# A hybrid attention and delta-rule block on one core: the streamed weight slots get 96 bytes more pitch

## The chip, the core and the metric

The program runs on one core of one Trainium2 chip. The metric is the device time of one execution in microseconds. The kernel before took 1091.93 us in the median of two runs (1091.35 and 1092.51).

## What is computed

Two layers of a transformer block over 256 tokens of width 1024, in float32:

```python
for l in range(DEPTH):                      # DEPTH = 2
    h = _rms_norm(x, norm_mix_pre[l])
    y = _hybrid_mixer(h, positions, w_in[l], ..., w_out[l], topk)   # sparse attention + gated delta rule
    x = x + _rms_norm(y, norm_mix_post[l])
    h = _rms_norm(x, norm_x_pre[l])
    mem_n = _rms_norm(mem, norm_mem[l])
    y = _memory_cross_attention(h, mem_n, w_xq[l], w_xkv[l], w_xo[l])
    x = x + _rms_norm(y, norm_x_post[l])
    h = _rms_norm(x, norm_ffn_pre[l])
    y = _swiglu(h, w_gu[l], w_down[l])      # FF_DIM = 2816
    x = x + _rms_norm(y, norm_ffn_post[l])
```

All weights (`w_in`, `w_out`, `w_xq`, `w_xkv`, `w_xo`, `w_gu`, `w_down`) are used once per layer. The mixer projects to queries, keys, values, index queries, the delta rule's inputs and two gates, picks 64 keys for each query, runs the delta rule in chunks and joins both paths by gates.

## The kernel before, in words

The weights are cut into 322 halves of 128 partitions by 1024 floats (4096 bytes on each partition, `HALF`), listed in the order of use in `ORDER`. Each half n goes through four steps on four engines:

1. SyncE waits until the half that held the raw slot has been used, and issues one DMA into raw slot n % 5 (line 470).
2. ScalarE waits for that DMA and writes a copy rounded to fp32r, the high part, into high slot n % 4 (line 412, in `highs`).
3. GpSimd, or VectorE for the halves that `vector_low` names, computes raw minus high, the low part, in place: the low slot n % 5 is the same memory as the raw slot (line 422, in `lows`).
4. TensorE waits for the low part (`weights_here`) and multiplies. A product of two float32 matrices is three fp32r matmuls: high by high, high by low and low by high (lines 525 to 527, in `product`; `pe.matmul(out, a, b)` loads a as the stationary operand and streams b as the moving one).

Three shapes of matmul make up nearly all of TensorE's work. In `wide_half` the weight slot is stationary and the activations `h_both` are streamed, 256 columns at a time, 24 matmuls for a half. In `wide_pair` (lines 554 and 555, the feed-forward gate and up products) the high slot is stationary against 512 columns and the low slot against 256, 16 matmuls for a half. In `tall` the activations are stationary and 512 columns of the weight slot are streamed, 12 matmuls for a half. Products without a weight slot stand beside them; one of these is the cross attention's scores, where `qx` is stationary and `kx_high` or `kx_low` is streamed.

Tensors are laid out by hand. `sb` puts each new tensor behind the last, rounded to 32 bytes, from byte 16512 on, on every partition alike. `raw` comes first, `high` second, and all others follow. The order of each engine's instructions is written out in the program; semaphores order the engines against each other.

The places of the slots, counted as the start address modulo 512 bytes: 16512 is 128 above a multiple of 512, and 4096 is a multiple of 512, so before the change all five raw and low slots and all four high slots start at place 128. So do `x`, `mem_feat`, `kx` and `vx`. Behind the constants the place is 480: `h_both`, `y`, `gates`, `conv`, `decay` and the rest, and with them the tensors that share their memory (`kx_high` in `y`, `qx_high` in `gates`, `y_high` in `region_b`, `pre_gain` in `gates`, `post_gain` in `region_c`), while `kx_low` lies in `kx` at place 128.

Of the kernel before, what the change touches and what calls it, by code (L numbers as in the profile page):

```python
# [17 lines left out]
F32R = mybir.dt.float32r  # L18
# [31 lines left out]
HALF = KT * P  # L50
# [22 lines left out]
ORDER = [(layer,) + key for layer in range(DEPTH) for key in stream_of(layer)]  # L73
FIRST_AT = [sum(key[0] < layer for key in ORDER) for layer in range(DEPTH + 1)]
RAWS, HIGHS = 5, 4
TOTAL = len(ORDER)
HALF_AT = {key: n for n, key in enumerate(ORDER)}

# [57 lines left out]
def program(nc, plan, x_in, mem_in, pos_in, weights, params, pre_gains, post_gains, consts, consts_b, m_dram, t_dram, out):  # L136
    with ExitStack() as ctx:
        top = [SBUF_START]

        def sb(name, cols, dt=F32, at=None, skip=0):  # L140

            start = top[0] if at is None else places[at.name] + 4 * skip
            t = nc.alloc_sbuf_tensor_at(f"sb_{name}", [P, cols], dt, offset=start, align_bytes=32)
            places[t.name] = start
            size = -(-cols * (2 if dt == BF16 else 4) // 32) * 32
            top[0] = max(top[0], start + size)
            assert top[0] <= SBUF_END, top[0]
            return t
# [7 lines left out]
            return ctx.enter_context(nc.semaphore(name))  # L156


        raw_t = sb("raw", RAWS * HALF)
        low_t = sb("low", RAWS * HALF, F32R, raw_t)  # L160
        high_t = sb("high", HIGHS * HALF, F32R)
        x_t = sb("x", TILES * D)
        mem_feat_t = sb("mem_feat", D * TILES)
        kx_t = sb("kx", D * TILES)
# [36 lines left out]
        pxt_high_t, pxt_low_t = sb("pxt_high", D * TILES, F32R, decay_t), sb("pxt_low", D * TILES, F32R, conv_t, D * TILES)  # L201
        psum = ctx.enter_context(nc.psum_tensor("psum", [P, 8, 512], F32))

        raw, high, low = (t[:, :].rearrange("p (r n) -> p r n", n=HALF) for t in (raw_t, high_t, low_t))
        x = x_t[:, :].rearrange("p (c d) -> p c d", c=TILES)
        feat = lambda t: t[:, 0:D * TILES].rearrange("p (k t) -> p k t", t=S)
        mem_feat, kx, y = feat(mem_feat_t), feat(kx_t), feat(y_t)
# [197 lines left out]
        def highs(act, done, upto):  # L405

            for n in range(done[0], min(upto, TOTAL)):
                act.wait_ge(raw_loaded[n % RAWS], 16 * (n // RAWS + 1))
# [6 lines left out]
        def lows(eng, done, upto, mine):  # L415


            for n in range(done[0], min(upto, TOTAL)):
                k = n % RAWS
# [37 lines left out]
        def _(sp):  # L457
# [8 lines left out]
            sp.dma_start(constb_t[:, :], consts_b).then_inc(masks_loaded, 16)  # L466
            for n in range(RAWS, TOTAL):

# [1925 lines left out]
def lay_out(inputs):  # L2394

    w = {k: np.asarray(v) for k, v in inputs.items()}
    stream = np.zeros((TOTAL, P, HALF), np.float32)

# [69 lines left out]
```

## Time and profile before

| | |
|---|---|
| two runs | 1091.35 and 1092.51 us, median 1091.93 us |
| profiled execution, first to last instruction (span) | 1091.1 us |
| profiled execution's own device time | not given apart; the runs lie 0.25 and 1.4 us above the span |
| TensorE matmul busy | 1079.2 us, 99% |
| TensorE weight load busy | 982.9 us, 90% |
| VectorE busy | 636.7 us, 58% |
| ScalarE busy | 565.8 us, 52% |
| GpSimd busy | 685.0 us, 63% |
| mean granted clock of TensorE | 0.999 of full speed |

Busy time of TensorE is the union of overlapping matmuls: one matmul of 256 columns is shown with some 283 ns from start to end, while the next starts some 120 ns behind it. The cost of a matmul in a stream is therefore read from the distance between two starts, not from its own duration. The other engines run one instruction at a time, and there the duration is the cost.

### The profile page before, as it was taken

Reading aid. Unit: us, or ns where it says so; the run is one execution under the profiler, and the core shown is the slowest. Engines: PE = TensorE matmul, PEld = TensorE weight load, DVE = VectorE, ACT = ScalarE, POOL = GpSimd, SP = SyncE. Lnnn points to the kernel's source line nnn. Section 1 sums busy time; section 2 is a strip of 40 time slices with the busy share of each in tenths; the row PEclk is TensorE's granted clock in tenths of the full one; section 3 lists DMA queues with packets and bytes.
Section 4 is the critical chain, followed back from the end, with each engine's and each line's share of the span. In section 5 each row is a group of like instructions: output and inputs, shape, how many; then the busy total and the mean of one; then the engine's idle time right before and its main releaser. Section 6 shows DMA issues by size and latency. Waiting matters only on the chain.

```text
span 1091.1 us, 19039 instructions
## 1 busy us (share of the span) xinstructions
PE 1079.2 (99%) x7650; PEld 982.9 (90%) x7650; DVE 636.7 (58%) x1144; ACT 565.8 (52%) x892; POOL 685.0 (63%) x359
## 2 busy tenths in 40 slices
PE   8999999999999999999999999999999999999997
PEld 7999999998898988888899999999988979888886
DVE  6788579355655652445558877793647545324454
ACT  7645854434656544444464567644346554444443
POOL 4886758627684447755477858685278544586442
PEclk9999999999999999999999999999999999999999
DMA  7544545624653655555555545556265355556553
GB/s 293 174 156 136 178 142 163 175 82 155 194 164 131 207 193 183 187 191 189 177 175 169 165 136 171 147 163 155 73 198 191 102 178 187 182 186 193 187 182 113
DMA packets 63335, 183.33 MB, mean 168 GB/s; under 512 B 18576, under 2 KB 19088, under 8 KB 63248
## 3 DMA queue, kind: packets, MB, share of 16 engines
q1 hardware_dynamic: 47936, 172.48, 48.9%
q10 hardware_dynamic: 15312, 9.64, 3.3%
q8 instruction: 61, 1.00, 0.4%
q14 instruction: 26, 0.21, 0.1%
HBM read 179.47 MB, written 2.62 MB: 167 GB/s over the span
## 4 chain that ended last, share of the span: by engine, by line
PE 94%; DVE 2%; DMA 2%; ACT 1%; issue 0%; POOL 0%; SPq 0%; DVEq 0%; POOLq 0%; ACTq 0%
PE psum L525 22%; PE psum L527 21%; PE psum L526 21%; PE psum L554 12%; PE psum L555 6%; DMA sb_raw<-weights 2%; PE psum L699 1%; PE psum L739 1%; PE psum L1128 1%; PE psum L919 1%; PE psum L912 1%; PE psum L794 1%; PE psum L629 1%; PE psum L722 1%; DVE sb_low L422 0%
## 5 line engine op out<-in xcount | busy, mean ns | idle before, releaser
L422 POOL TENSOR_TENSOR sb_low<-sb_raw,sb_high 128x1024 fp32r<-128x1024 f32 x257 | 626.5, 2453 | 313.6 <-ACT sb_high L412 299.4
L412 ACT ACTIVATE sb_high<-sb_raw 128x1024 fp32r<-128x1024 f32 x322 | 340.2, 1061 | 379.5 <-DMA sb_raw<-weights 344.5
L525 PE MATMUL psum<-sb_h_both,sb_high 128*128 128x256 f32 x1096 | 311.3, 284 | 0.4 <-DVE sb_ff L2353 0.4
L527 PE MATMUL psum<-sb_h_both,sb_low 128*128 128x256 f32 x1096 | 309.6, 283 | 0.0
L526 PE MATMUL psum<-sb_h_both,sb_high 128*128 128x256 f32 x1096 | 308.7, 282 | 0.0
L525 PEld LDWEIGHTS psum<-sb_h_both,sb_high 128*128 128x128 f32 x1096 | 207.0, 189 | 2.1 <-DVE sb_ff L2353 0.8
L526 PEld LDWEIGHTS psum<-sb_h_both,sb_high 128*128 128x128 f32 x1096 | 206.8, 189 | 0.1
L527 PEld LDWEIGHTS psum<-sb_h_both,sb_low 128*128 128x128 f32 x1096 | 205.6, 188 | 0.0
L554 PE MATMUL psum<-sb_h_both,sb_high 128*128 128x512 f32 x544 | 191.8, 394 | 0.0
L555 PE MATMUL psum<-sb_h_both,sb_low 128*128 128x256 f32 x544 | 152.1, 280 | 0.0
L422 DVE TENSOR_TENSOR sb_low<-sb_raw,sb_high 128x1024 fp32r<-128x1024 f32 x65 | 94.2, 1449 | 83.3 <-ACT sb_high L412 83.0
L554 PEld LDWEIGHTS psum<-sb_h_both,sb_high 128*128 128x128 f32 x544 | 102.1, 188 | 24.9 <-issue 0.2
L555 PEld LDWEIGHTS psum<-sb_h_both,sb_low 128*128 128x128 f32 x544 | 102.0, 188 | 0.6
L2047 DVE SCALAR_TENSOR_TENSOR sb_conv<-psum,sb_param,sb_conv 128x255 f32<-128x255 f32 (+1 forms) x144 | 58.0, 473 | 30.9 <-ACT sb_conv L1450 30.8
L525 PE MATMUL psum<-sb_high,sb_ff 128*128 128x512 f32 x176 | 69.8, 396 | 0.0
L527 PE MATMUL psum<-sb_high,sb_ff 128*128 128x512 f32 x176 | 69.7, 396 | 0.0
L526 PE MATMUL psum<-sb_low,sb_ff 128*128 128x512 f32 x176 | 69.7, 396 | 0.0
L2339 DVE TENSOR_REDUCE sb_y<-psum 128x512 f32<-128x1024 f32 x17 | 20.8, 1223 | 57.2 <-PE psum L555 57.2
L2346 DVE TENSOR_REDUCE sb_y<-psum 128x512 f32<-128x1024 f32 x17 | 20.8, 1224 | 37.5 <-PE psum L555 37.5
L527 PEld LDWEIGHTS psum<-sb_high,sb_ff 128*128 128x128 f32 x176 | 33.1, 188 | 8.1
L525 PEld LDWEIGHTS psum<-sb_high,sb_ff 128*128 128x128 f32 x176 | 33.1, 188 | 7.9
L526 PEld LDWEIGHTS psum<-sb_low,sb_ff 128*128 128x128 f32 x176 | 33.1, 188 | 7.2
(326 smaller groups left out, 1764.5 us busy)
## 6 DMA issues: line engine op xcount, KB each, us to landing
sb_raw<-weights SPq DMA_DIRECT2D x322, 512.0 KB, 3.5
sb_pre_gain<-pre_gains ACTq DMA_DIRECT2D x6, 512.0 KB, 4.7
sb_post_gain<-post_gains ACTq DMA_DIRECT2D x6, 512.0 KB, 4.8
sb_kx<-mem SPq DMA_DIRECT2D x2, 512.0 KB, 4.7
sb_x<-x SPq DMA_DIRECT2D x1, 1024.0 KB, 10.8
t_dram<-sb_sq ACTq DMA_DIRECT2D x4, 256.0 KB, 2.9
out<-sb_x SPq DMA_DIRECT2D x4, 256.0 KB, 2.1
m_dram<-sb_m ACTq DMA_DIRECT2D x8, 64.0 KB, 2.1
```

What stands on the lines that cost most here:

```text
L412: nc.scalar.activation(high[:, n % HIGHS, :], raw[:, n % RAWS, :], ACT.Copy).then_inc(high_ready, 1)
L422: eng.tensor_tensor(low[:, k, :], raw[:, k, :], high[:, n % HIGHS, :].bitcast(F32), ALU.subtract).then_inc(low_ready[k], 1)
L525: pe.matmul(out, a[0], b[0], start=start, stop=False, **kw)
L526: pe.matmul(out, a[0], b[1], start=False, stop=False, **kw)
L527: return pe.matmul(out, a[1], b[0], start=False, stop=stop, **kw)
L554: pe.matmul(o, w[0][:, k * P:(k + 1) * P], h_both[:, k, :, :], start=(k == 0), stop=False)
L555: mm = pe.matmul(o[:, 0:S], w[1][:, k * P:(k + 1) * P], h[0][:, k, :], start=False, stop=(k == KT - 1))
L629: tr = pe.transpose(o[:, k * P:(k + 1) * P], xn[:, c, b * P:(b + 1) * P], ident)
L699: mm = pe.matmul(o[:, i * P:(i + 1) * P], conv[:, hd, c * P:(c + 1) * P], conv[:, other + hd, c * P:(c + 1) * P], start=True, stop=True)
L2047: V.scalar_tensor_tensor(out=conv[:, blk, d:S], in0=bank(CONV_SLOTS[j])[:, b * S:(b + 1) * S - d], scalar=tap(3 - d, blk), in1=conv[:, blk ...
L2339: V.tensor_reduce(ff_sum["gate"], ff_pair("gate"), AX_X, ALU.add).then_inc(dve_ff.sem, dve_ff.mark(("sum", "gate", i)))
L2346: link(V.tensor_reduce(ff_sum["up"], ff_pair("up"), AX_X, ALU.add), dve_ff, ("sum", "up", i))
```

## The change

A slot now takes `SLOT` = 1024 + 24 floats, 4192 bytes, of which the first 4096 are used, in all three tensors. The views `raw`, `high` and `low` cut the 24 floats off, so that every instruction has the shape and the length of before.

```diff
 RAWS, HIGHS = 5, 4
+SLOT = HALF + 24
 TOTAL = len(ORDER)
-        raw_t = sb("raw", RAWS * HALF)
-        low_t = sb("low", RAWS * HALF, F32R, raw_t)
-        high_t = sb("high", HIGHS * HALF, F32R)
+        raw_t = sb("raw", RAWS * SLOT)
+        low_t = sb("low", RAWS * SLOT, F32R, raw_t)
+        high_t = sb("high", HIGHS * SLOT, F32R)
-        raw, high, low = (t[:, :].rearrange("p (r n) -> p r n", n=HALF) for t in (raw_t, high_t, low_t))
+        raw, high, low = (t[:, :].rearrange("p (r n) -> p r n", n=SLOT)[:, :, 0:HALF] for t in (raw_t, high_t, low_t))
```

The raw and low slots now start at places 128, 224, 320, 416 and 0, the high slots at 96, 192, 288 and 384. Slot n % 5 meets slot n % 4, so over 20 halves every pairing occurs. Nine slots of 96 bytes more also move everything behind them by 864 bytes: the tensors that were at place 128 are now at 480 (`x`, `kx`, `vx`), and those that were at 480 are now at 320 (`h_both`, `y`, `gates` and the rest). With the added line left out of the numbering, the order of instructions on each of the five engines is the same as before, with the same shapes and the same waits.

## Rows read from the trace of the kernel before

**Rows 1.** Page: busy us (share of span) by engine; TensorE clock in 40 slices.

```profile
PE 1079.2 (99%) x7650; PEld 982.9 (90%) x7650; DVE 636.7 (58%) x1144; ACT 565.8 (52%) x892; POOL 685.0 (63%) x359
...
PEclk9999999999999999999999999999999999999999
```

**Rows 2.** Page: the chain that ended last, share of the span by engine.

```profile
PE 94%; DVE 2%; DMA 2%; ACT 1%; issue 0%; POOL 0%; SPq 0%; DVEq 0%; POOLq 0%; ACTq 0%
```

**Rows 3.** Chain in order of time, all pieces on weight transfers over 0.56 us (start, us).

```profile
2.19 6.89 DMA sb_raw<-weights
...
20.66 3.44 DMA sb_raw<-weights
...
544.83 5.39 DMA sb_raw<-weights
...
889.89 3.46 DMA sb_raw<-weights
```

**Rows 4.** Timeline of TensorE, a wide stretch (start us, us, what); ten matmuls between.

```profile
139.79 0.28 PE L527 MATMUL psum<-sb_h_both,sb_low 128*128 128x256 f32 x1
...
141.10 0.28 PE L526 MATMUL psum<-sb_h_both,sb_high 128*128 128x256 f32 x1
```

**Rows 5.** Timeline of TensorE, cross attention scores; five matmuls between.

```profile
310.38 0.28 PE L525 MATMUL psum<-sb_kx_high,sb_qx_high 128*128 128x256 f32 x1
...
311.08 0.28 PE L525 MATMUL psum<-sb_kx_high,sb_qx_high 128*128 128x256 f32 x1
```

**Rows 6.** Timeline of TensorE, tall products; six matmuls between.

```profile
261.14 0.40 PE L525 MATMUL psum<-sb_high,sb_y_high 128*128 128x512 f32 x1
...
262.78 0.40 PE L526 MATMUL psum<-sb_low,sb_y_high 128*128 128x512 f32 x1
```

**Rows 7.** Groups by line and shape: count | busy us, mean ns | idle before.

```profile
L525 PE MATMUL psum<-sb_h_both,sb_high 128*128 128x256 f32 x1096 | 311.3, 284 | 0.4 <-DVE sb_ff L2353 0.4
...
L554 PE MATMUL psum<-sb_h_both,sb_high 128*128 128x512 f32 x544 | 191.8, 394 | 0.0
...
L555 PE MATMUL psum<-sb_h_both,sb_low 128*128 128x256 f32 x544 | 152.1, 280 | 0.0
...
L526 PE MATMUL psum<-sb_low,sb_ff 128*128 128x512 f32 x176 | 69.7, 396 | 0.0
...
L525 PEld LDWEIGHTS psum<-sb_h_both,sb_high 128*128 128x128 f32 x1096 | 207.0, 189 | 2.1 <-DVE sb_ff L2353 0.8 <-issue 0.7 <-DVE sb_h_both L1884 0.3
...
L525 PEld LDWEIGHTS psum<-sb_high,sb_y_high 128*128 128x128 f32 x64 | 12.1, 188 | 2.9
```

**Rows 8.** Lines 422, 412 and 1601: durations in ns, min/median/max.

```profile
L422 POOL TENSOR_TENSOR sb_low<-sb_raw,sb_high x257: 2352/2401/3447, 10.7 to 1072.9; 128x1024 fp32r<-128x1024 f32 x129
...
L422 DVE TENSOR_TENSOR sb_low<-sb_raw,sb_high x65: 1206/1224/3345, 9.4 to 1076.6; 128x1024 fp32r<-128x1024 f32 x65
...
L412 ACT ACTIVATE sb_high<-sb_raw x322: 1040/1061/1159, 7.8 to 1074.4; 128x1024 fp32r<-128x1024 f32 x161
...
L1601 ACT ACTIVATE sb_kx_high<-sb_kx x4: 1054/1058/1061, 301.0 to 837.5; 128x1024 fp32r<-128x1024 f32 x4
```

**Rows 9.** Lines 1874 and 1915 on VectorE: durations in ns, min/median/max.

```profile
L1874 DVE SCALAR_TENSOR_TENSOR sb_region_a<-sb_x,sb_tiny,sb_pre_gain x20: 743/746/752, 19.7 to 830.2; 128x512 f32<-128x512 f32 x20
...
L1915 DVE SCALAR_TENSOR_TENSOR sb_x<-psum,sb_tiny,sb_x x24: 739/746/752, 283.6 to 1087.6; 128x512 f32<-128x512 f32 x24
```

**Rows 10.** Page: DMA issues, KB each, median us from issue to landing.

```profile
sb_raw<-weights SPq DMA_DIRECT2D x322, 512.0 KB, 3.5
...
sb_pre_gain<-pre_gains ACTq DMA_DIRECT2D x6, 512.0 KB, 4.7
...
sb_kx<-mem SPq DMA_DIRECT2D x2, 512.0 KB, 4.7
```

**Rows 11.** Waits of TensorE for low parts: us in total, times, longest.

```profile
PEld psum L525 <- DVE sb_low L422: 2.0, 5, 1.2
```

## The prediction, made before the run

> **What bounds the kernel now.** I read the page's busy times first [rows 1]: TensorE's matmuls are busy 99% of the span of 1091.1 us, and its granted clock is full, which is the 2.4 GHz level, in all 40 slices. No other engine is above 63%. The chain of waits agrees [rows 2]: 94% of it lies on TensorE, 2% each on VectorE and the DMA, 1% on ScalarE. So the end is set by the distance from one matmul to the next, and by the few places where TensorE waits.
>
> The distance is read from two starts with the matmuls between. In a wide stretch [rows 4] it is 1.31 us over eleven steps, 119 ns for 256 columns. In the cross attention's scores [rows 5] it is 0.70 us over six, 117 ns for the same 256 columns. In the tall products [rows 6] it is 1.64 us over seven, 234 ns for 512 columns. At 2.4 GHz one column a cycle would be 107 and 213 ns. So every fp32r matmul takes about 10% more than its columns, and that tenth is the only large sum that a layout could possibly touch. The other thing to see is what waits: TensorE's listed waits for a low part sum to 2.0 us in five places [rows 11], and the transfers that stand on the chain in pieces of some length are four [rows 3], all at a stage's start.
>
> **The change part by part.** It removes no instruction, adds none and moves none; each keeps its shape. What changes is only where operands start. I cost each reader and writer of a slot by rows in which the same work is done at other places.
>
> 1. TensorE reading the slots. The three stretches differ in just what the change alters. In rows 4 the stationary operand starts at place 128 (a weight slot) and the streamed one at 480. In rows 5 the stationary one is at 480, and the streamed one at 480 (`kx_high`, two of three matmuls) or 128 (`kx_low`). In rows 6 it is at 480 against 128. Distances of 119, 117 and 234 ns = 2 x 117 leave no room for a conflict that depends on the place: same place and different place cost alike, up to the 2 ns that rounded starts over so few steps can't resolve. The weight loads say the same: 189 ns for a slot at 128, 188 ns for `y_high` at 480 [rows 7]. Cost taken: 0. The bounds come from the difference of rows 4 and 5, 2 ns: on the 3 x 1096 + 544 = 3832 matmuls of 256 columns and, at twice that, the 544 + 3 x 176 = 1072 of 512 columns [rows 7] (the shown lines; those of 525, 526 and 527 have equal counts), it is 7.7 + 4.3 = 12 us to either side. I take 0 because the longer series of 512 columns, at places like those of rows 5 exchanged, gives the same 117 ns per 256.
>
> The Trainium skill (SBUF — State Buffer, the table of bandwidths under "A bandwidth-pool intuition that's wrong") puts TensorE's reading of the streamed operand at some 614 GB/s, that is 2 bytes per partition and cycle; by that figure 256 columns of 4 bytes would take 213 ns wherever they start, and the sum would be 0 with a far slower stream than there is. The 117 to 119 ns of the rows contradict the figure, the measurement decides, and so the page can't be used to say what the last tenth is.
>
> 2. ScalarE's copy into the high slot, 322 times. Raw and high slot both at 128 take 1061 ns in the median; the same copy of 1024 floats from `kx` at 128 to `kx_high` at 480 takes 1058 ns [rows 8]. Cost 0, bounds -3 to +3 ns per copy, which its 48% of idle time hides.
>
> 3. VectorE's subtraction, 65 times, 1224 ns undisturbed. The nearest rows with two SBUF sources at different places are line 1874 (`x` at 128, gain at 480): 746 ns, and 746 ns too for line 1915, which has only one source in SBUF [rows 9]. A second source at another place costs nothing there. Cost 0, cover 42% idle time.
>
> 4. GpSimd's subtraction, 257 times, 2401 ns [rows 8]. No row of GpSimd has other places, so this is bounded by the others: 0 by rows 8 and 9 on the two other engines, and at the far end the 3447 ns that this same instruction reaches at its slowest in this trace. I take 0, since both engines that can be compared show none. What hides it is TensorE's 24 x 119 ns = 2.86 us for a wide half; what it costs without that cover is the rival on the slow side.
>
> 5. The transfers, 322, 3.5 us each [rows 10]. A 512 KB transfer to a place of 480 (`pre_gain`) has 4.7 us, and one to a place of 128 (`kx`) has 4.7 us as well [rows 10]; both share the engines with others. Cost 0. Upper bound: all transfers go from 3.5 to 4.7 us, and the four that stand on the chain [rows 3] give 4 x 1.2 = +4.8 us; the rest are issued when a slot is freed and cover it. The Trainium skill (DMA: Bandwidth & Descriptors, "How a descriptor splits into AXI transactions") speaks against the change: a descriptor that starts off a multiple of 256 B reads from the boundary below and pays for the bytes before. The slot at 224 would then pay for 7 x 32 B extra instead of 4, the one at 0 for none; over 4096 B this is at most 2% of a transfer, and by it the sum would be +0.3 us at worst. The equal 4.7 us of rows 10 show nothing of it.
>
> 6. Everything behind the slots moves by 864 bytes. This is the same question for the same instructions, since the new places (480 and 320) only exchange one for another. Cost 0.
>
> **Sum:** 1091.1 us of span + 0 = 1091.1 us; the shown runs lie 0.25 and 1.4 us above that span, so their median of 1091.93 us is the forecast. Within 2% (about 22 us) counts as no change.
>
> **The rivals.** (A) Nothing happens, 1091.9 us, chance 0.86; its own range is 1089 (the 2.0 us of waits and a little more gone) to 1097 (the bound of the transfers).
>
> (B) The tenth above the column rate is a collision between the weight load and the stream, or between two engines, at equal places, and spreading the slots dissolves it. Price: 119 - 107 = 12 ns x 3832 + 21 ns x 1072 = 46 + 23 = 69 us, 1023 us. It needs about a third of that to count as faster. For it: the tenth is there and I have no row that explains it. Against: rows 4 to 6 have equal and unequal places at one rate. Chance 0.03.
>
> (C) The slow side: GpSimd's subtraction gets slower when its two sources start at different places, and it becomes the engine that sets the pace of the wide stretches. The point from which it decides is 2.86 us; today it is at 2.40. At the 3.4 us of its slowest instances, each of the 3 x 1096 / 24 = 137 wide halves takes 0.55 us longer: +75 us, 1167 us. It takes 3.02 us, 26% more than today, for slower by 2%. For it: no row of GpSimd at other places. Against: ScalarE and VectorE show none. Chance 0.03.
>
> (D) A small real effect of the place on TensorE's distance, up to the 12 us of step 1, either way: 1080 or 1104 us at the ends. Chance 0.07, nearly all of it within 2%.
>
> (E) The change doesn't do what it says: addresses modulo 512 are not what the memory's parts go by, or the nine slots still collide as often. That gives 1091.9 us again and can't be told from (A) by the time; 0.01 beside it, as most of such a case is inside (A).
>
> The range of 1088 to 1097 us holds (A) and a part of (D) and leaves out some 0.1 to 0.15. Chances: faster 0.04 (B and the end of D), within 2% 0.92, slower 0.04 (C and the other end of D).
>
> **What the profile after would show.** Step 1: the starts in a wide stretch still 119 ns apart, in tall products 234 ns, weight loads 188 ns. Steps 2 to 4: medians of lines 412 and 422 at 1061, 1224 and 2401 ns. Step 5: 3.5 us to landing, and the same four pieces on the chain. The page: TensorE 99%, clock full. The forecast is wrong if the distance of wide matmuls moves by 3 ns or more, which would be (B) or (D), or if line 422 on GpSimd passes 2.86 us with TensorE's waits for it growing far beyond 2 us, which would be (C).

## The result and the profile after

The changed kernel took 1082.33 us in the median of two runs (1081.53 and 1083.13) against 1091.93 us; the ratio is 0.9912, 95% interval 0.9891 to 0.9933. Four further runs beside the kernel before gave 1083.14 against 1092.09 us, ratio 0.9917 (0.9904 to 0.9930). So it is faster by 0.8 to 0.9%, 9 to 10 us. That is within 2%, but outside the forecast range of 1088 to 1097 us, and more than the spread of the runs. Of the rivals it is (D), which had 7%.

The page of the profiled execution after, with the same rows as [rows 1, 2] of before (the busy line, the clock, the chain by engine):

```profile
span 1079.8 us, 19038 instructions
...
PE 1067.9 (99%) x7649; PEld 975.0 (90%) x7650; DVE 633.8 (59%) x1144; ACT 564.9 (52%) x892; POOL 684.0 (63%) x359
...
PEclk9999999999999999999999999999999999999999
...
PE 97%; DMA 1%; DVE 1%; ACT 1%; issue 0%; POOL 0%; SPq 0%; DVEq 0%; POOLq 0%; ACTq 0%
```

TensorE is as full as before and at the same clock, for 11.3 us less. What became shorter is the distance from one matmul to the next. The timeline of TensorE in a wide stretch (15 steps between the first two rows) and in tall products (21 steps between the last two):

```profile
135.47 0.28 PE L527 MATMUL psum<-sb_h_both,sb_high 128*128 128x256 f32 x1
...
137.24 0.28 PE L527 MATMUL psum<-sb_h_both,sb_high 128*128 128x256 f32 x1
...
257.03 0.40 PE L526 MATMUL psum<-sb_high,sb_y_high 128*128 128x512 f32 x1
...
261.89 0.39 PE L526 MATMUL psum<-sb_high,sb_y_high 128*128 128x512 f32 x1
```

This is 1.77 / 15 = 118.0 ns where [rows 4] had 119, and 4.86 / 21 = 231.4 ns where [rows 6] had 234. A few rows are too coarse for a difference of this size, so I summed the distances between successive starts over all records of a kind, in both traces. Wide and equal matmuls (256 columns, full width, a weight slot on one side, 3864 of them): 471.3 us before, 463.5 after, -7.8. Tall ones (512 columns, 1103): 259.9 and 257.1, -2.8. The pair pattern (544 of 512 and 544 of 256 columns): 191.0 and 190.1, -0.9. All the rest: +0.2. The sum is -11.3 us, all of the span's change, and these sums include TensorE's waits, which [rows 11] and the same row after put at 2.0 us each.

The other engines did nothing new. Durations of lines 423 and 413 (lines 422 and 412 before; [rows 8]), ns as min/median/max:

```profile
L423 POOL TENSOR_TENSOR sb_low<-sb_raw,sb_high x257: 2348/2403/3397, 10.4 to 1062.5; 128x1024 fp32r<-128x1024 f32 x129
L423 DVE TENSOR_TENSOR sb_low<-sb_raw,sb_high x65: 1214/1225/3127, 9.1 to 1066.3; 128x1024 fp32r<-128x1024 f32 x65
...
L413 ACT ACTIVATE sb_high<-sb_raw x322: 1041/1061/1167, 7.5 to 1064.1; 128x1024 fp32r<-128x1024 f32 x161
```

The medians moved by at most 2 ns though raw and high slots now start at different places. The weight transfers have 3.6 us to landing where [rows 10] had 3.5.

### The profile page after: what moved, and what is told of

Its sections match the earlier page's. It is cut to its first block, busy times and chain, and to the rows that moved or that the text cites. A ratio compares the mean times of both kernels' runs of the same rounds, so it can differ in the third digit from the quotient of the medians.

```text
span 1079.8 us, 19038 instructions
## 1 busy us (share of the span) xinstructions
PE 1067.9 (99%) x7649; PEld 975.0 (90%) x7650; DVE 633.8 (59%) x1144; ACT 564.9 (52%) x892; POOL 684.0 (63%) x359
## 4 chain that ended last, share of the span: by engine, by line
PE 97%; DMA 1%; DVE 1%; ACT 1%; issue 0%; POOL 0%; SPq 0%; DVEq 0%; POOLq 0%; ACTq 0%
PE psum L526 22%; PE psum L528 22%; PE psum L527 22%; PE psum L555 12%; PE psum L556 6%; PE psum L700 1%; PE psum L740 1%; DMA sb_raw<-weights 1%; PE psum L1129 1%; PE psum L630 1%; PE psum L920 1%; PE psum L913 1%; PE psum L795 1%; PE psum L723 1%; PE psum L884 0%; PE psum L894 0%
## 5 line engine op out<-in xcount | busy, mean ns | idle before, releaser
L423 DVE TENSOR_TENSOR sb_low<-sb_raw,sb_high 128x1024 fp32r<-128x1024 f32 x65 | 85.0, 1308 | 94.1 <-ACT sb_high L413 93.8
L2340 DVE TENSOR_REDUCE sb_y<-psum 128x512 f32<-128x1024 f32 x17 | 20.8, 1222 | 52.4 <-PE psum L556 52.4
L526 PE MATMUL psum<-sb_mem_high,sb_high 128*128 128x256 f32 x128 | 38.1, 298 | 1.0 <-DVE sb_mem_low L1790 1.0
```

The lines of the kernel that those rows point to most:

```text
L423: eng.tensor_tensor(low[:, k, :], raw[:, k, :], high[:, n % HIGHS, :].bitcast(F32), ALU.subtract).then_inc(low_ready[k], 1)
L526: pe.matmul(out, a[0], b[0], start=start, stop=False, **kw)
L2340: V.tensor_reduce(ff_sum["gate"], ff_pair("gate"), AX_X, ALU.add).then_inc(dve_ff.sem, dve_ff.mark(("sum", "gate", i)))
```

## The experiments

The question was which of the moved places matters. Theory R: the place of TensorE's streamed operand relative to its stationary one. Theory S: the spread of the slots, for whichever engine. Theory A: the absolute place of the tensors behind the slots.

**1. Only the shift, and 3. the change again.** The first leaves the slots as they were and moves the rest as the change does:

```diff
         high_t = sb("high", HIGHS * HALF, F32R)
+        sb("pad", 216)
```

> The slots keep their old pitch of 4096 bytes and all nine start at place 128; an unused tensor of 864 bytes behind them moves everything else to the places it has in the changed kernel (480 and 320). Theory R: what counts is the place of the streamed operand relative to the stationary one, modulo 512; it is 352 before and 192 here, so matmuls of 256 columns on h_both drop from about 120.7 ns to about 118 ns and the time to 1080 to 1086 us, as in the changed kernel. Theory S (the spread of the slots against each other is what counts, for whichever engine): nothing changes, 1092 us. Theory A (the absolute place of the tensors behind the slots counts): 1082 us as well, told from R by the next run.

Measured: 1077.07 us against 1092.09, ratio 0.9859 (0.9847 to 0.9872). Without any spread of the slots the gain is larger than the change's, and 3 us larger than the range of theory R. Theory S, by which nothing was to happen here, falls as the only cause.

> The changed kernel as it is, timed beside the two above on one chip: 1080 to 1084 us, ratio to the kernel before 0.990 to 0.993. All theories expect the same; it is the yardstick for the other two.

Measured: 1083.14 us, ratio 0.9917 (0.9904 to 0.9930), 6 us slower than the shift alone on the same chip. The extra pitch as such costs time once the rest is well placed.

**2. Only the pitch**, with the rest back at its old places:

```diff
         high_t = sb("high", HIGHS * SLOT, F32R)
+        sb("pad", 40)
```

> The slots have the new pitch of 4192 bytes, and 160 unused bytes behind them bring everything else back to its old place modulo 512 (128 and 480). Theory S: 1082 us, all of the gain. Theory A: 1092 us, none of it. Theory R: the streamed h_both at 480 now meets stationary starts at nine places, most of them better than the one of before; matmuls of 256 columns average 118 to 119.5 ns, time 1082 to 1088 us.

Measured: 1086.28 us, ratio 0.9956 (0.9940 to 0.9972), with runs from 1083.8 to 1091.6. About two thirds of the change's gain remain; neither S (all) nor A (none), but inside R's 1082 to 1088 us. The wide matmuls of its profile, which is that of its fastest run, sum to 465.3 us (471.3 before, 463.5 with the change).

**4. The places by themselves.** A kernel in which only TensorE works, each series 48 matmuls on one source line. It ran once, as did those of experiments 5 and 12:

```
pe.matmul(psum[:, t % 4, 0:n], stat[:, s/4 + 128*k : ...], move[:, m/4 + 256*k : ...])   # k = t % 8, t = 0 .. 47
```

> Only TensorE works: series of 48 fp32r matmuls behind one another, nothing of the reference is computed. The stationary operand steps by 512 bytes, the streamed one by 1024. Series 1 to 17 (256 columns) put the streamed start 0, 32, ... 512 bytes behind a multiple of 512 with the stationary start at 0; the next 16 move the stationary start instead; the next 15 move both alike; then 17 series with 512 columns, and 4 with shifts of 4 to 24 bytes. Theory R: distances between 116 and 121 ns that depend on the difference of the two places, the same ones in the first and the second sweep mirrored, and constant where both move alike; slow near a difference of 352, faster near 192. Theory S: all series at the same distance, near 119 ns. Theory A: the sweep of the streamed place varies, the sweep of the stationary place does not, and the sweep of both varies like the first.

Measured, in the timeline of TensorE, where the rows of one series are merged (start us, us; the distance is the difference of two successive starts over 48). Lines 52 to 61 stream from 0, 32, ... 288 bytes with the stationary operand at 0:

```profile
24.20 5.92 PE L52 MATMUL psum<-sb_move,sb_stat 128*128 128x256 f32 x48
29.96 5.82 PE L53 MATMUL psum<-sb_move,sb_stat 128*128 128x256 f32 x48
35.62 5.82 PE L54 MATMUL psum<-sb_move,sb_stat 128*128 128x256 f32 x48
41.28 5.91 PE L55 MATMUL psum<-sb_move,sb_stat 128*128 128x256 f32 x48
47.02 5.86 PE L56 MATMUL psum<-sb_move,sb_stat 128*128 128x256 f32 x48
52.72 5.86 PE L57 MATMUL psum<-sb_move,sb_stat 128*128 128x256 f32 x48
58.42 5.82 PE L58 MATMUL psum<-sb_move,sb_stat 128*128 128x256 f32 x48
64.07 5.84 PE L59 MATMUL psum<-sb_move,sb_stat 128*128 128x256 f32 x48
69.75 5.92 PE L60 MATMUL psum<-sb_move,sb_stat 128*128 128x256 f32 x48
75.50 5.82 PE L61 MATMUL psum<-sb_move,sb_stat 128*128 128x256 f32 x48
```

Line 52 (difference 0): (29.96 - 24.20) / 48 = 120.0 ns. Line 53 (32): 117.9. Line 55 (96): 119.6. Line 58 (192): 117.7. From line 60 (256) on the values repeat. Read from all starts but the first few of each series, the table of distances in ns by the difference streamed minus stationary is:

| difference, bytes | 0 | 32 | 64 | 96 | 128 | 160 | 192 | 224 |
|---|---|---|---|---|---|---|---|---|
| 256 columns | 120.0 | 117.7 | 117.8 | 119.9 | 118.6 | 118.7 | 117.8 | 118.3 |
| 512 columns | 226.7 | 233.3 | 228.9 | 233.5 | 233.4 | 234.2 | 233.4 | 233.2 |

Moving the stationary operand instead gives the same values at the same differences to 0.2 ns, but for one: 117.3 instead of 118.7 ns at 160, in both periods. So the difference alone doesn't fix every value; whether the rest is the absolute place or what ran before, this run can't tell. Moving both alike gives 120.0 at every one of 15 places; three of them, lines 85 to 87, with the start of 88:

```profile
211.97 5.91 PE L85 MATMUL psum<-sb_move,sb_stat 128*128 128x256 f32 x48
217.72 5.91 PE L86 MATMUL psum<-sb_move,sb_stat 128*128 128x256 f32 x48
223.47 5.91 PE L87 MATMUL psum<-sb_move,sb_stat 128*128 128x256 f32 x48
229.22 5.91 PE L88 MATMUL psum<-sb_move,sb_stat 128*128 128x256 f32 x48
```

Theory A falls here: the sweep of the stationary place varies like that of the streamed one, and moving both, at difference 0 at least, changes nothing. R stands, with a period of 256 bytes and not the 512 of the change's description. For 512 columns the differences are larger, up to 7.5 ns, and sharper:

```profile
298.19 11.05 PE L100 MATMUL psum<-sb_move,sb_stat 128*128 128x512 f32 x48
309.08 11.37 PE L101 MATMUL psum<-sb_move,sb_stat 128*128 128x512 f32 x48
320.28 11.16 PE L102 MATMUL psum<-sb_move,sb_stat 128*128 128x512 f32 x48
331.28 11.37 PE L103 MATMUL psum<-sb_move,sb_stat 128*128 128x512 f32 x48
```

The distances are 226.9, 233.3 and 229.2 ns at differences 0, 32 and 64.

**5. The kernel's own address patterns.** The wide, pair and tall sequences of the kernel (high, high, low against the two parts of `h_both`, and so on), alone on TensorE, with activations d bytes behind the slots.

> Only TensorE works, nothing of the reference is computed. The three address patterns of the kernel (wide, pair, tall) in series of 48, the activations d = 0, 16, ... 240 bytes behind the weight slots modulo 256 (before the change d is 96, in the shifted kernel of the first experiment 192), then the wide pattern with stationary operands of only 32 and 64 columns at d = 0, 96, 160, 192. Theory R (the place of the stream relative to the stationary operand, modulo 256): wide 120 ns at d = 96 and 113 to 118 at 192; tall 234 ns at 96 and 229 at 192; every d its own value. Theory L, which names the mechanism within R (the load of the next stationary operand and the running stream read the same memory and collide): with loads of 32 and 64 columns the distance falls towards the 107 ns of the columns and the differences between the four d shrink to under 1 ns. If instead the stream alone pays (each start off some boundary), narrow loads change nothing: 118 to 120 ns.

Measured, in ns (pair: mean of its two matmuls, over whole pairs):

| d | 0 | 32 | 64 | 96 | 128 | 160 | 192 | 224 |
|---|---|---|---|---|---|---|---|---|
| wide | 120.0 | 116.6 | 117.8 | 120.0 | 118.5 | 117.3 | 113.3 | 118.4 |
| pair | 173.3 | 173.3 | 174.5 | 175.0 | 175.5 | 173.3 | 176.7 | 173.3 |
| tall | 226.7 | 233.4 | 233.3 | 234.2 | 233.4 | 233.3 | 228.9 | 233.3 |

Before the change every wide half had d = 96, the slowest value but for a tie, and every tall half 234.2, the slowest of its row. That is why nearly any other layout wins. The run also has the places between, in steps of 16 bytes: wide takes 113.3 ns at d = 112 too. Theory L, by which shorter loads bring the distance down to the columns, fell: with a stationary operand of only 32 columns, whose loads the trace shows with 108 ns instead of 192, the wide pattern still takes 117.8, 117.5, 113.3 and 113.3 ns at d = 0, 96, 160 and 192, and with 64 columns 113.3, 117.1, 117.1 and 119.0. Narrow loads change which d is good; they neither reach 107 ns nor remove the dependence.

**6 to 8. Other shifts of the same kernel**, differing in one number (40, 16 and 48 floats of padding for d = 0, 160 and 32):

```diff
         high_t = sb("high", HIGHS * HALF, F32R)
+        sb("pad", 40)
```

> The kernel before with 160 unused bytes behind the slots: slots at place 128 as before, all else at 288 and 128, so d = 0 modulo 256. By the table of the fourth experiment against the kernel before (d = 96): 256 columns 120.0 for 119.9 ns on some 4230 matmuls, +0.4 us; tall, at -d, 226.7 for 234.2 ns on some 1090, -8.2 us; the streams of 512 in the pair pattern 226.7 for 233.5 on 544, -3.7 us. Theory R: 1080.5 us (1078 to 1084). Theory O (what helped was another engine's access or chance of alignment, not TensorE's two operands): no relation to the table, 1092 us or anything.

Measured: 1088.27 us against 1092.46, ratio 0.9962 (0.9947 to 0.9977): faster as expected, but 8 us above the number and outside the range of 1078 to 1084 us; of the three shifts it was expected as the fastest and came out the slowest. The gain was 4.2 us where 11.5 were expected, and most of the missing 7.3 are located: the pair pattern went to 235.9 + 116.7 ns (232.9 + 118.3 before), +0.8 us where -3.7 was expected, and the tall sum fell by 6.4 us, not 8.2. The mean of the pair's two is 176.3 ns there, against 173.3 in its own series in the table above; at d = 32, 96, 160 and 192 kernel and table agree to 0.6 ns. Why not at 0 is open.

> The same with 64 unused bytes, d = 160. By the table: 256 columns 118.7 for 119.9 ns, -5.1 us; tall at -160 = 96 modulo 256 233.5 for 234.2, -0.8 us; pair 234.2 for 233.5, +0.4 us. Theory R: 1086.5 us (1084 to 1089). Theory O: no relation to the table.

Measured: 1084.21 us, ratio 0.9922 (0.9908 to 0.9937), at the lower end of what was expected.

> The same with 192 unused bytes, d = 32. By the table: 256 columns 117.7 for 119.9 ns, -9.3 us; tall at -32 = 224 233.2 for 234.2, -1.1 us; pair 233.3 for 233.5, -0.1 us. Theory R: 1081.5 us (1078 to 1084). Theory O: no relation to the table.

Measured: 1080.61 us, ratio 0.9893 (0.9877 to 0.9910), within 1 us of the number. Theory O expected no relation to the table. Two of the three times follow it; in the third the wide and tall sums do and the pair's doesn't. What speaks most against O is the next run.

**11. A shift by one period** (64 floats of padding, 256 bytes):

> The kernel before with 256 unused bytes behind the slots. All tensors behind them move by a half of 512 bytes. Theory R with the period of 256 bytes that the fourth experiment showed: d is 96 as before, wide 120 ns, tall 234 ns, 1091 to 1093 us, no change. A period of 512 in the whole kernel, or any theory by which it is the move itself that helps: 1077 to 1088 us.

Measured: 1093.02 us against 1092.43, ratio 1.0005 (0.9996 to 1.0014). Everything behind the slots moved, the difference modulo 256 did not, and neither did the time.

**9. Two pads, and 10. the shift again.** The table has its best wide value at 192 and its best tall value at 0, so a second pad behind `h_both` gives each its own:

```diff
         high_t = sb("high", HIGHS * HALF, F32R)
+        sb("pad", 24)
 ...
         h_both_t = sb("h_both", 2 * D * TILES, F32R)
+        sb("pad_2", 16)
```

> The kernel before with 96 unused bytes behind the slots and 64 more behind h_both: the wide and pair patterns get d = 192 as in the first experiment, the tall ones, ff, y and ox among them, d = 0. By the tables of the fourth and fifth experiment the tall distance goes from 229 to 233 ns there to 227 ns on some 1090 matmuls, and the 384 wide ones on mem_high get 120 instead of 118 ns. Theory R: 2 to 4 us less and 1 us more, 1075 us (1072 to 1077), faster than the first experiment's kernel beside it. Theory O: nothing to expect beside 1077 us.

> The kernel of the first experiment again (864 unused bytes behind the slots), as the yardstick for the one above on the same chip: 1075.5 to 1078.5 us.

Measured: 1076.15 us, ratio 0.9852 (0.9838 to 0.9867), beside 1078.05 us, ratio 0.9863 (0.9847 to 0.9880). The tall matmuls did what the table says, six steps on `ox` in the timeline of the first:

```profile
335.09 0.39 PE L527 MATMUL psum<-sb_high,sb_ox_high 128*128 128x512 f32 x1
...
336.45 0.39 PE L527 MATMUL psum<-sb_high,sb_ox_high 128*128 128x512 f32 x1
```

1.36 / 6 = 227 ns. The shifted kernel has d = 192 there, for which the table has 228.9, and took 233.5 on `ox` in experiment 1 and 227 to 230 in experiment 10: one program, the same addresses, two executions. In total the tall sum is 254.0 us against 255.4 in experiment 10. Whether the whole kernel is faster than the shifted one is open: the two intervals overlap. Both beat the kernel before and the change.

**12. What kind of cost it is.**

> Only TensorE works, nothing of the reference is computed. First single streams of 128 to 512 columns in fp32r at d = 0, 96 and 192, then the same in bf16 with 256 and 512 columns, then the wide pattern at d = 192 after six different series. If the tenth above the column rate is a cost per matmul (the load of the next operand), fp32r distance minus columns is the same from 128 to 512; if it is a cost per column, it grows in proportion; 13 ns at 256 and 20 ns at 512 lie between. bf16: 107 to 110 and 213 to 216 ns with no dependence on d if the cost comes with the four-byte stream. Wide at d = 192: if the distance of 113 ns is a property of the place alone, it is 113 after every series; if it depends on how the two streams fell into step (the real kernel with d = 192 shows stretches at 113 and at 118 ns), it is 113 after some and 118 after others.

Measured at d = 0, fp32r streams of 128 to 512 columns, in the timeline of TensorE:

```profile
30.47 5.55 PE L89 MATMUL psum<-sb_act,sb_high 128*128 128x192 f32 x48
35.86 5.93 PE L90 MATMUL psum<-sb_act,sb_high 128*128 128x256 f32 x48
41.63 7.21 PE L91 MATMUL psum<-sb_act,sb_high 128*128 128x320 f32 x48
48.67 8.48 PE L92 MATMUL psum<-sb_act,sb_high 128*128 128x384 f32 x48
56.99 10.07 PE L93 MATMUL psum<-sb_act,sb_high 128*128 128x448 f32 x48
66.91 11.09 PE L94 MATMUL psum<-sb_act,sb_high 128*128 128x512 f32 x48
77.84 5.47 PE L95 MATMUL psum<-sb_act,sb_high 128*128 128x128 f32 x48
```

The distances are 112 ns for 192 columns, 120 for 256, 147 for 320, 173 for 384, 207 for 448 and 228 for 512 (111.7, 120.0, 146.7, 173.3, 206.7 and 226.7 without the first few of each series). Less the columns at 2.4 GHz that is 32, 13, 13, 13, 20 and 13 ns. 128 and 192 columns cost the same 112 ns at every d: a floor. Above the floor the excess is neither per matmul nor per column; at d = 0 it comes as two or three times about 6.7 ns, while at d = 192 it lies between such values (117.8 ns for 256 columns, 202.1 for 448: 11 and 15 ns). In bf16 the distances are 109.2 ns for 256 columns and 215.8 for 512, the same at d = 0, 96 and 192:

```profile
L109 PE MATMUL psum<-sb_act,sb_high x48: 272/273/282, 183.6 to 188.7; 128*128 128x256 bf16 x48
```
```profile
L111 PE MATMUL psum<-sb_act,sb_high x48: 272/272/273, 199.2 to 204.3; 128*128 128x256 bf16 x48
```

Both series take 5.1 us from the first to the last start. In fp32r the same three places gave 120.0, 120.1 and 117.8 ns for 256 columns. So at these places only the four-byte operands show the dependence; the bf16 loads are shorter too, 98 ns against 188, so this doesn't tell which of the two operands it hangs on. The last part showed that history matters: the wide pattern at d = 192 ran at 113.3 ns after wide at 0, wide at 32 and tall at 192, and at 117.8 ns after tall at 0, pair at 192 and wide at 96. First rows of the two kinds of series and of what follows them (lines 116 and 117, then 118 and 119):

```profile
236.15 0.40 PE L116 MATMUL psum<-sb_act,sb_high 128*128 128x256 f32 x2
...
241.61 0.39 PE L117 MATMUL psum<-sb_high,sb_act 128*128 128x512 f32 x1
...
252.50 0.28 PE L118 MATMUL psum<-sb_act,sb_high 128*128 128x256 f32 x1
...
258.15 0.39 PE L119 MATMUL psum<-sb_act,sb_high 128*128 128x512 f32 x1
```

5.46 / 48 = 113.8 ns for the one and 5.65 / 48 = 117.7 ns for the other, with equal addresses. The real kernel with d = 192 shows the same two levels. A stretch of experiment 1, 14 steps apart:

```profile
599.82 0.28 PE L526 MATMUL psum<-sb_h_both,sb_high 128*128 128x256 f32 x1
...
601.41 0.28 PE L528 MATMUL psum<-sb_h_both,sb_low 128*128 128x256 f32 x1
```

1.59 / 14 = 113.6 ns. I divided the undisturbed stretches on `h_both` into groups of twelve steps: of 230 such groups 104 ran below 115 ns and 118 between 117 and 118; in experiment 10, the same kernel, 155 and 66 of 229. The tall pattern has two levels as well: at d = 192 it took 228.9 ns in experiment 5 and 233.3 here (line 123), at equal addresses. Each value of the two tables comes from one series behind one other, so where a place has two levels, the table shows one of them.

## Why the prediction was wrong

**Step 1 failed.** It said that the three stretches "leave no room for a conflict that depends on the place". They had places 128 against 480, 480 against 480 or 128, and 480 against 128, and I took them for equal and unequal cases. By the table of experiment 4 their differences modulo 256 are 96, then 0 or 160, and 160: 119.9, 120.0 or 118.7, and 234.2 ns, which is 2 x 117.1. The three happened to be points of nearly equal cost. (The series don't fit rows 5 exactly: by the starts in the trace it took 117.8 ns there, in a sequence that mixes the two differences.) A comparison of a few places says nothing about the others when the cost has eight or more values over a period that one doesn't know. The 117 ns of rows 5 was also read too finely: over six steps the rounding of the rows leaves 2 ns, as much as the whole effect. The step's second support, the weight loads of 189 and 188 ns, is none: they are 188 ns after the change as well, while the distances moved.

The bounds of that step, 12 us to either side, did hold the value of -9 to -10 us, and rival (D) named it. What was wrong is its chance of 7%, and that the range left it out: with bounds of 12 us from rows that couldn't resolve them, the range had to reach down to 1080 us. By the counts of the whole trace, 4432 matmuls of 256 columns and 1648 of 512 against the 3832 and 1072 of the shown lines, the same 2 and 4 ns are some 15 us. The prediction's own sign of being wrong, a wide distance that moves by 3 ns, would have missed it too: it moved by 2 ns, from 119.9 to 117.9 on `h_both`, and made -7.8 us.

**Step 6 failed with it.** It said that the new places "only exchange one for another". They don't for a pair of operands, since the slots don't move along. Moving what lies behind them is the larger part of the effect: the shift alone gives -15 us, the pitch alone -6 us, both together -9 us, because the spread averages over good and bad differences. The mean over the eight differences of the table is 118.6 ns for 256 columns and 232.1 for 512; in the trace after, matmuls of `ff` with 512 columns have a mean distance of 231.6 ns.

**Steps 2 to 5 held.** ScalarE's copy stayed at 1061 ns, VectorE's subtraction at 1225, GpSimd's at 2403, the transfers at 3.6 us. GpSimd was bounded only by other engines before; now it has its own row with sources at different places. Rival (C) is gone. Of the Trainium skill's rule on starts off a multiple of 256 B (DMA: Bandwidth & Descriptors, "How a descriptor splits into AXI transactions") nothing can be told here: the 3.6 us lie inside the 3.5 to 3.7 us of the kernels of experiments 1, 6 to 11 and of before, whose slots all start at place 128. The rule also speaks of what a transaction reads, and a slot is what these transfers write.

**Rival (B)** had the right question, since the tenth above the column rate is where the gain is, but at 69 us the wrong size. No layout reached the column rate: the best wide distance is 113.3 ns, the best tall one 226.7. The Trainium skill (SBUF — State Buffer, "Who interferes with whom") gives TensorE two independent read ports, one for the stream and one for the weight load, and has it wait on nobody. These runs don't show who waits for whom, but a distance that depends on both operands' relative place is not what two independent readers would give, and the measurement decides. The 614 GB/s of the Trainium skill (SBUF — State Buffer, "A bandwidth-pool intuition that's wrong"), from which step 1 worked out 213 ns, stand there for bf16, and the step carried them over to four-byte operands.

Not shown is the mechanism. The experiments fix what the cost depends on (the relative place modulo 256 bytes, the columns, the width of the load, the history) and where it didn't show (both operands moved alike at difference 0, everything moved by 256 bytes at 96, bf16 at three places). A collision between the stream and the next load is the obvious guess, but the narrow loads of experiment 5 speak against its simplest form and no run took the load away, so it stays a guess.

## What to carry to other kernels

Where TensorE is at 99% with fp32r matmuls, the start addresses of its two operands relative to each other are a tuning parameter worth up to 1.5% here, free of any instruction: pad once, and sweep the pad in steps of 32 bytes over 256. Time the whole kernel at each step: the pad that the tables put first of three, d = 0, came last. The change, which spreads the slots, bought 9 us here, one good place for all of them 15. And to rule a dependence out, measure the distance over some fifty steps at many places, not over six at three.

## What the hardware showed unexpectedly

- Two fp32r series with the same addresses and shapes can run at 113.3 or at 117.8 ns per matmul (228.9 or 233.3 for 512 columns), depending on what ran before, and stay there for 48 matmuls. It differs between executions of one kernel too.
- The distance of fp32r matmuls has a floor of 112 ns at 128 and 192 columns with full weight loads, and above it an excess over the column rate that doesn't grow evenly: at d = 0 it is 13 ns for 256, 320, 384 and 512 columns, but 20 for 448.
- A shift of 4 bytes between the operands (experiment 4, line 117) gave 123.3 ns, one of 16 bytes 116.7 ns: the dependence goes on below the 32 bytes of the sweep.
